# Moving the query products of three token chunks from the first stage of a hybrid layer into its attention stage

**Trace summary.** One profiled execution on the slowest core, in us unless ns is written; L12 is line 12 of the kernel. 1 busy time (PEld: TensorE's weight loads), 2 busy tenths in 40 slices (PEclk: granted clock), 3 DMA queues, 4 the chain that ended last, 5 costly groups with the idle time before them and its releaser, 6 DMA issues.

```text
span 773.0 us, 10546 instructions; the slowest of 8 cores (767.3 to 773.0 us)
## 1 busy us (share of the span) xinstructions
PE 711.9 (92%) x3147; PEld 285.1 (37%) x3147; DVE 408.7 (53%) x444; ACT 418.2 (54%) x527; POOL 144.9 (19%) x120
## 2 busy tenths in 40 slices
PE   3575887999999999999999999999999999999993
PEld 0031332333333333333334444444444444444441
DVE  0041675456656565545554447456435556565567
ACT  1143544999999999999975332222221223223133
POOL 1045320000000000000003341291000323223234
PEclk9986998999999999999999999999999999999997
DMA  8979470011111121100017654450300212221124
GB/s 245 340 222 277 124 216 8 12 44 42 48 41 42 51 67 42 49 14 15 21 58 254 232 213 185 164 190 21 116 0 28 75 65 80 81 83 72 65 83 163
DMA packets 23256, 80.16 MB, mean 104 GB/s; under 512 B 2849, under 2 KB 5409, under 8 KB 21026
## 3 DMA queue, kind: packets, MB, share of 16 engines
q1 hardware_dynamic: 23202, 79.48, 32.0%
HBM read 64.52 MB, written 8.39 MB: 94 GB/s over the span
## 4 chain that ended last, share of the span: by engine, by line
PE 84%; DMA 5%; DVE 4%; issue 2%; SPq 2%; ACT 1%; POOL 1%; DVEq 0%; ACTq 0%; POOLq 0%
PE pb L791 18%; PE pb L847 18%; PE pb L766 16%; PE pb L1074 14%; PE pb L1081 7%; PE pb L1093 5%; DMA xst<-x_t 5%; PE pb L530 2%; PE pb L589 2%; DVE kT L663 1%; DVE st L1130 1%; DVE rr L1126 1%; SPq L314 1%; POOL hxT L396 1%; SPq L232 1%
## 5 line engine op out<-in xcount | busy, mean ns | idle before, releaser
L751 ACT ACTIVATE pt<-pb 128x1024 bf16<-128x1024 f32 x288 | 264.3, 1359 | 7.4 <-PE pb L766 7.4
L766 PE MATMUL pb<-qT,kT 128*128 128x512 bf16 x576 | 170.5, 378 | 1.9 <-DVE qT L681 1.9
L791 PE MATMUL pb<-pt,Vaug 128*128 128x512 bf16 x576 | 170.4, 377 | 0.4 <-ACT pt L751 0.4
L804 DVE RECIPROCAL rden<-pb 64x512 f32<-64x512 f32 x32 | 107.4, 3355 | 93.5 <-PE pb L791 93.5
L847 PE MATMUL pb<-hxT,wbf 128*128 128x512 bf16 x640 | 138.5, 379 | 0.0
L1074 PE MATMUL pb<-hxT,wgt 128*128 128x512 bf16 x512 | 115.7, 379 | 1.9 <-DVE ycv L954 1.9
L847 PEld LDWEIGHTS pb<-hxT,wbf 128*128 128x128 bf16 x640 | 62.5, 98 | 75.8 <-issue 0.5
L766 PEld LDWEIGHTS pb<-qT,kT 128*128 128x128 bf16 x576 | 55.2, 96 | 70.9 <-issue 2.3
L1045 ACT ACTIVATE sgc<-pb 128x512 f32<-128x512 f32 x32 | 19.1, 598 | 104.1 <-PE pb L1074 102.6
L791 PEld LDWEIGHTS pb<-pt,Vaug 128*128 128x128 bf16 x576 | 37.0, 96 | 103.9 <-issue 103.7
L1074 PEld LDWEIGHTS pb<-hxT,wgt 128*128 128x128 bf16 x512 | 50.0, 98 | 62.5 <-issue 2.3
(11 more groups left out here) (103 smaller groups left out, 601.7 us busy)
## 6 DMA issues: line engine op xcount, KB each, us to landing
wst<-w_blk SPq DMA_DIRECT2D x40, 512.0 KB, 4.2
wa<-w_ada SPq DMA_DIRECT2D x8, 1024.0 KB, 17.3
xst<-x_t SPq DMA_DIRECT2D x8, 1024.0 KB, 11.9
wst<-x SPq DMA_DIRECT2D x16, 512.0 KB, 3.3
out<-rr SPq DMA_DIRECT2D x15, 512.0 KB, 2.7
wst<-w_ada SPq DMA_DIRECT2D x8, 512.0 KB, 4.3
rdsw<-rden SPq DMA_DIRECT2D x32, 128.0 KB, 2.2
wst<-w_o SPq DMA_DIRECT2D x8, 512.0 KB, 3.7
```

Source lines behind the costliest of these rows:

```text
L751: act.activation(out=pt[i % 4][:], in_=Sps[i % 3][:], func=AF.Exp, scale=SM_SCALE).then_inc(s_exp, 1)
L766: ins = pe.matmul(Sps[i % 3][:, j * 512:(j + 1) * 512], lhsT=kT[:, h, kt * 128:(kt + 1) * 128], rhs=qT[:, qc, h, :], start=True, stop=True)
L791: ins = pe.matmul(accp[:, hh * 512:(hh + 1) * 512], lhsT=Vaug[:, kt, vbase:vbase + 128], rhs=pt[i % 4][:, j * 512:(j + 1) * 512], start=(k ...
L804: dve.reciprocal(out=rden[r][drow, :], in_=acc[drow, :]).then_inc(s_ad, 1)
```

**Starting point.**

| what | value |
|---|---|
| time, median of 3 | 774.28 us (773.19 to 840.23) |
| profiled execution | 774.04 us, span of its slowest core 773.0 us |
| TensorE (PE) busy | 711.9 us, 92% |
| ScalarE (ACT) busy | 418.2 us, 54% |
| VectorE (DVE) busy | 408.7 us, 53% |
| GpSimd (POOL) busy | 144.9 us, 19% |
| chain that ended last | PE 84%, DMA 5%, DVE 4% |
| first exponential of attention | starts at 132.20 us |

**Computes.**

```python
def _mla_q(cq, q_norm_g, w_uq):
    q = _rms_norm(cq, q_norm_g) @ w_uq          # cq: 256 wide
    q = q.reshape(cq.shape[:-1] + (MLA_HEADS, QK_NOPE + QK_ROPE))
    return q[..., :QK_NOPE], q[..., QK_NOPE:]
...
    hx = x * (1 + scale_x[:, None, :]) + shift_x[:, None, :]
    hc = ctx * (1 + scale_c) + shift_c
    px = _split_proj(hx @ w_in)
    pc = _split_proj(hc @ w_in)
    kn_c, v_c = _mla_kv(pc[5], kv_norm_g, w_ukv)
    kr_c = pc[6]
    kn_x, v_x = _mla_kv(px[5], kv_norm_g, w_ukv)
    kr_x = _axial_rope(px[6], rope_tables)
    qn_x, qr_x = _mla_q(px[4], q_norm_g, w_uq)
    qr_x = _axial_rope(qr_x, rope_tables)
    ...
    att_x = _mla_attend_blocked(qn_x, qr_x, kn_all, kr_all, v_all)   # softmax over 2,304 keys
    y_x = _mixer_out(px, att_x, conv_w, w_out_conv, w_out_mla, w_o)
    x_new = _layer_norm(DEEPNORM_ALPHA * x + gate_x[:, None, :] * y_x, ln_g, ln_b)
```

**Modification.** The query products of chunk 1 stay in the first stage, four heads in each of two later chunks. Those of chunks 2 to 4 (48 matmuls of 512 columns, 24 evictions on VectorE) go into attention: after step 5 of each of the first 24 heads, the products for one head of the next query chunk go into the accumulator bank that this head does not use, and VectorE multiplies them by the rotary table into qT. The normed compressed queries of all chunks are kept. The two accumulator banks now alternate by head. The reciprocal is written straight to the numerators' partitions, which removes the copy of the numerators and 32 DMAs; the terms of the output gate go one to a head and no longer one to a pair. In the first stage the keys come before the sum of the query squares, two weight casts come earlier on ScalarE, the DMA order is changed, and the rotary tables are cut into two smaller ones. The common wait before attention becomes single waits ahead of the first score products.

```diff
-STREAM = [("w", 0), ("w", 1), ("u", 0), ("w", 2), ("w", 3), ("u", 1), ("u", 2)] + [("g", i) for i in range(8)]
+STREAM = [("w", 0), ("w", 1), ("u", 0), ("w", 2), ("w", 3), ("u", 1), ("u", 2)] + [("g", i) for i in range(8)] + [("b", 0)]
...
 UPS = [("sk", 0, 0)]
 for _p in range(1, 6):
+    UPS += [("k", _p - 1, c) for c in range(4)]
     if _p >= 2:
         UPS.append(("sq", _p - 1, 0))
-    UPS += [("k", _p - 1, c) for c in range(4)]
     if _p < 5:
         UPS.append(("sk", _p, 0))
     UPS += [("v", _p - 1, kt) for kt in range(KCH[_p - 1][2], KCH[_p - 1][2] + KCH[_p - 1][3])]
-    if _p >= 2:
-        UPS += [("q", _p - 1, h) for h in range(8)]
+    if _p in (2, 3):
+        UPS += [("q", 1, h) for h in range(4 * _p - 8, 4 * _p - 4)]
...
+    def tab_q(n, h):
+        return tabq[n % 2][:, 0:512] if h % 2 else tabq[n % 2][:, 512:1024]
+
+    def tabq_dma(n):
+        if n >= 2:
+            sp.wait_ge(s_uqe, 8 * (n - 1))
+        sp.dma_start(out=tabq[n % 2][0:64, 0:512], in_=tabq_d[n]).then_inc(s_tq[n], 16)
+        sp.dma_start(out=tabq[n % 2][64:128, 512:1024], in_=tabq_d[n]).then_inc(s_tq[n], 16)
...
         x_dma(0, 0)
         x_dma(0, 1)
+        tabk_dma(0)
         stream_dma(3)
         stream_dma(4)
-        tab_dma(0)
+        x_dma(1, 0)
         stream_dma(5)
+        x_dma(1, 1)
+        tabk_dma(1)
         stream_dma(6)
-        x_dma(1, 0)
-        x_dma(1, 1)
+        tabq_dma(0)
         x_dma(2, 0)
-        tab_dma(1)
+        x_dma(2, 1)
+        tabk_dma(2)
         krot_dma(0)
-        x_dma(2, 1)
         krot_dma(1)
         x_dma(3, 0)
-        tab_dma(2)
         x_dma(3, 1)
+        tabk_dma(3)
         krot_dma(2)
+        tabq_dma(1)
         for u in range(7, 10):
             stream_dma(u)
-        tab_dma(3)
         krot_dma(3)
         krot_dma(4)
...
-        for p in range(6):
-            if p < 5:
-                W = KCH[p][1]
-                if p:
-                    act.wait_ge(*up_mm_count(("sk", p - 1, 0)))
-                square(p, 0, sqk[:, :W], bank(0)[:, :W])
-            if p >= 2:
-                rstd("sq", p - 1, rsq[:], 256.0)
-            if p >= 1:
-                even_keys(p - 1)
-            if p == 1:
-                w_cast(2)
-                w_cast(3)
-            if p < 5:
-                rstd("sk", p, rsk[:, :W], 128.0)
-            if p >= 1:
-                values(p - 1)
-            if 1 <= p < 5:
-                for h in range(2):
-                    if p >= 2:
-                        act.wait_ge(*up_mm_count(("sq", p - 1, 0)))
-                    square(p, 1 + h, sqq[:, h, :], bank(2 + h))
-            if p == 1:
-                scale_up(1)
-                scale_up(2)
+        def square_keys(ci):
+            W = KCH[ci][1]
+            if ci:
+                act.wait_ge(*up_mm_count(("sk", ci - 1, 0)))
+            square(ci, 0, sqk[:, :W], bank(0)[:, :W])
+
+        def square_queries(ci, h):
+            if ci >= 2:
+                act.wait_ge(*up_mm_count(("sq", ci - 1, 0)))
+            square(ci, 1 + h, sqq[:, h, :], bank(2 + h))
+
+        square_keys(0)
+        rstd("sk", 0, rsk[:, :NCTX], 128.0)
+        w_cast(2)
+        w_cast(3)
+        square_keys(1)
+        even_keys(0)
+        rstd("sk", 1, rsk[:], 128.0)
+        values(0)
+        scale_up(1)
+        square_queries(1, 0)
+        square_queries(1, 1)
+        scale_up(2)
+        for ci in range(2, 5):
+            square_keys(ci)
+            even_keys(ci - 1)
+            rstd("sq", ci - 1, rsq[:], 256.0)
+            rstd("sk", ci, rsk[:], 128.0)
+            values(ci - 1)
+            square_queries(ci, 0)
+            square_queries(ci, 1)
+        even_keys(4)
+        rstd("sq", 4, rsq[:], 256.0)
+        values(4)
...
         for ci in range(2, 5):
             compressed(ci, 0)
+            keys(ci - 1)
             sum_queries(ci - 1)
-            keys(ci - 1)
             compressed(ci, 1)
             sum_keys(ci)
             values(ci - 1)
             compressed(ci, 2)
-            queries(ci - 1, range(0, 4))
+            if ci < 4:
+                queries(1, range(4 * ci - 8, 4 * ci - 4))
             compressed(ci, 3)
-            queries(ci - 1, range(4, 8))
+        keys(4)
         sum_queries(4)
-        keys(4)
         values(4)
-        queries(4, range(8))
...
+        def queries(heads):
+            dve.wait_ge(s_pool_const, 11)
+            dve.wait_ge(s_tq[0], 32)
+            for h in heads:
+                dve.wait_ge(s_uqmm, h + 1)
+                dve.tensor_tensor(out=qT[:, 0, h, :], in0=up_bank(("q", 1, h)), in1=tab_q(0, h),
                                   op=ALU.mult).then_inc(s_uqe, 1)
 
         dve.wait_ge(s_px, 2)
         dve.tensor_copy(out=krot[0][64:128, 0:NCTX], in_=bank(1)[64:128, 0:NCTX]).then_inc(s_krc, 1)
         norm_keys(0)
         odd_keys(0)
-        dve.wait_ge(s_pool_const, 11)
         rotary_terms(1)
         norm_keys(1)
         for ci in range(2, 5):
-            norm_queries(ci - 1)
             odd_keys(ci - 1)
             rotary_terms(ci)
+            norm_queries(ci - 1)
             norm_keys(ci)
-            queries(ci - 1)
+            if ci < 4:
+                queries(range(4 * ci - 8, 4 * ci - 4))
+        odd_keys(4)
         norm_queries(4)
-        odd_keys(4)
-        queries(4)
-
-    def join_0(e):
...
+    def acc(g):
+        return accp[:, (g % 2) * 512:(g % 2 + 1) * 512]
+
+    def att_rows(g):
+
+        return (slice(0, 64), slice(64, 128)) if g % 2 == 0 else (slice(64, 128), slice(0, 64))
 
     def sync_1():
-        join_0(sp)
-        sp.dma_start(out=bgate[:], in_=badag_d).then_inc(s_bg, 16)
-        for pr in range(16):
-            for hh in range(2):
-                nrow, drow = att_rows(hh)
-                sp.wait_ge(s_ad, 5 * pr + 2 * hh + 1)
-                sp.dma_start(out=rdsw[pr % 2][nrow, :], in_=rden[pr % 2][drow, :]).then_inc(
-                    s_rdsw[2 * (pr % 2) + hh], 16)
-            if 1 <= pr <= PRE_D1 - 10:
-                stream_dma(9 + pr)
+        tabq_dma(2)
+        for u in range(10, PRE_D1):
+            stream_dma(u)
+        tabq_dma(3)
...
-            if i >= 3:
+            if i == 0:
+                pe.wait_ge(s_ckvn, 5)
+                pe.wait_ge(s_t12, 8)
+                for r, n in ((0, 48), (1, 32), (2, 48), (3, 32)):
+                    pe.wait_ge(s_krl[r], n)
+            elif i == 1:
+                pe.wait_ge(s_cqn, 8)
+            elif i == 2:
+                pe.wait_ge(s_ln, 9)
+                pe.wait_ge(s_kte, 20)
+                pe.wait_ge(s_kto, 20)
+                pe.wait_ge(s_vt, 18)
+            else:
                 pe.wait_ge(s_exp, i - 2)
+            if ktp == 0:
+                if qc == 0:
+                    pe.wait_ge(s_kto if hh else s_kte, 16 + c + 1)
+                pe.wait_ge(s_uqe, 8 * qc + h + 1)
...
+            g = 8 * qc + 2 * c + hh
...
-            pr = qc * 4 + c
-            if ktp == 0 and pr:
-                pe.wait_ge(s_ad, 5 * (pr - 1) + 2 * hh + 2)
+            if ktp == 0 and g >= 2:
+                pe.wait_ge(s_ad, 2 * (g - 1))
+            if ktp == 0 and 1 <= g <= 24:
+                pe.wait_ge(s_uqe, 8 + g)
             pe.wait_ge(s_exp, i + 1)
             vbase = c * 192 + hh * 64
             for j in range(2):
                 kt = 2 * ktp + j
-                ins = pe.matmul(accp[:, hh * 512:(hh + 1) * 512], lhsT=Vaug[:, kt, vbase:vbase + 128],
-                                rhs=pt[i % 4][:, j * 512:(j + 1) * 512], start=(kt == 0), stop=(kt == 17))
+                ins = pe.matmul(acc(g), lhsT=Vaug[:, kt, vbase:vbase + 128], rhs=pt[i % 4][:, j * 512:(j + 1) * 512],
+                                start=(kt == 0), stop=(kt == 17))
             ins.then_inc(s_pv, 1)
+            if ktp == 5 and g < 24:
+                if g:
+                    pe.wait_ge(s_ad, 2 * g)
+                h = g % 8
+                for k in range(2):
+                    ins = pe.matmul(acc(g + 1), lhsT=wuq_bf[:, k, h * 128:(h + 1) * 128],
+                                    rhs=cqn[:, k, (qc + 1) * 512:(qc + 2) * 512], start=(k == 0), stop=(k == 1))
+                ins.then_inc(s_uqmm, 1)
 
     def vector_1():
-        join_0(dve)
-        for pr in range(16):
-            qc, c = divmod(pr, 4)
-            r = pr % 2
-            for hh in range(2):
-                nrow, drow = att_rows(hh)
-                acc = accp[:, hh * 512:(hh + 1) * 512]
-                dve.wait_ge(s_pv, 18 * pr + 9 * hh + 9)
-                dve.reciprocal(out=rden[r][drow, :], in_=acc[drow, :]).then_inc(s_ad, 1)
-                dve.tensor_copy(out=num[r][nrow, :], in_=acc[nrow, :]).then_inc(s_ad, 1)
-            for hh in range(2):
-                dve.wait_ge(s_rdsw[2 * r + hh], 16 * (pr // 2 + 1))
-            dve.wait_ge(s_ad, 5 * pr + 4)
-            dve.tensor_tensor(out=attT[:, c, qc * 512:(qc + 1) * 512], in0=num[r][:], in1=rdsw[r][:],
```

(132 more changed lines are left out.)

3 lines of the change are left out of this document (removed).

**Forecast.** It took attention to be bound by ScalarE, so the end follows the first exponential: about 30 us earlier (9, 8 less 2, 11 and 4), less 1.5 us added in attention, gave 746 us, 736 to 757 in 8 cases of 10.

**Outcome.** Run time went down by 3.3%.

The changed kernel takes 748.37 us (median) against 773.86 us for the kernel before in the same comparison, a ratio of 0.9666 with a 95% interval of 0.9653 to 0.9679. That is 25.5 us less, inside the predicted range of 736 to 757, 2.4 us above the predicted 746. The ratio leaves out the slow executions (840 us before, 880 after) and gives 25.9 us, the figure used from here on.

A forecast was written before the change was run, and what follows sets the result against it.

The forecast's parts named there:

- attention is bound by ScalarE: Attention: 288 exponentials of 0.918 us fill 264.3 us, ScalarE idle 7.4 us only, so the end follows the first exponential.
- chunk 2 would begin about 11 us sooner: First stage: chunk 2's tokens, asked for some 9 us earlier on the sync queue, let it begin about 11 us sooner.
- the later chunks at 9 us together: First stage: chunks 2 to 4 take 12.7, 12.7 and 11 us instead of 15.4 each, saving about 9 us together.
- the last chunk's queries at 8 less 2 us: Between the last chunk's values and attention: its queries cost about 8 us; ScalarE's remaining evictions take back about 2.
- keys first with finer waits at about 4: First stage: finer waits and keys ahead of the sums give about 4 us.
- the queries' term: Query products leaving the first stage: about 9 us in chunks 2 to 4, about 8 after the last values, less about 2.
- 1.5 us for attention: Attention: two query matmuls of 0.43 us fit into TensorE's 0.47 us left a head, with 1.5 us added in all.
- the bank would be free in time: Attention: a reciprocal of 3.36 us and a multiply are done before step 5 wants the accumulator bank.
- The rival in which each insertion stops ScalarE for 1.3 us: Attention: scores held back 1.3 us in 24 heads, 31 us, first stage giving only 8: 797 us; chance of slower 0.02.

**Why the prediction was right.**

The main cause: attention runs at ScalarE's pace for about 263 us wherever it starts, and the first exponential came 26.6 us earlier, at 105.6 instead of 132.2 us. Two parts of the change carry nearly all of it. With the query products alone put back into the first stage the kernel took 762.7 us, so their move is worth 14.8 us of 25.9 (both by the ratios to the kernel before, 0.9857 and 0.9666, times 774 us). With chunk 2's token loads and the two weight casts alone put back it took 758.3 us, 10.0 us more than the changed kernel; in the kernel before, with these two edits alone, the gain was 8.3 us (764.8 against 773.3).

Point by point, as the prediction had them:

- It said that attention is bound by ScalarE and that the end moves with the first exponential. That held. The stretch from first to last exponential is 262.9 us before and 264.1 after, and what lies behind it did not change by more than 1 us.
- It said that chunk 2 would begin about 11 us sooner because the sync queue had stood behind a weight load. Chunk 2's compressed keys and values were done 10.3 us sooner (the next matmul starts at 62.06 instead of 72.34 us), so the size was right, in part by luck: it had the tokens asked for some 9 us earlier, and they were asked for 14.9 us earlier, but the load took 4.5 us longer. The queue stood because the weight's buffer waited for a cast that ScalarE had behind the context's keys. With only the order of the loads put back, and the cast left early, 5.6 of the 10 us were lost; what the order alone does, with the cast late, was not run.
- It priced the later chunks at 9 us together. This term was too large: from chunk 2's keys to the last chunk's keys it is 37.7 us instead of 44.4, 6.8 us. Before, it had taken 15.4 us for each of the three steps, and the last is 13.7; after, it had taken 12.7 us for the first two, and they are 14.3 and 13.4. TensorE now waits 3.3 us for the normed queries, which VectorE makes only after the odd keys and the rotary terms.
- It priced the last chunk's queries at 8 less 2 us, and keys first with finer waits at about 4. From the last keys' product to the first exponential the gain was 8.7 us (14.6 to 5.9), which holds parts of both. With the sums put back ahead of the keys the changed kernel lost 4.3 us, so the term of 4 was about right once the queries had left.
- Its sum was 11 us for the tokens, 15 for the queries (9, 8, less 2) and 4 for order and waits, 30 in all, where 26.6 came. The traces give 10.3 us for the tokens; from there to the first exponential 59.9 us before, 47.9 with the queries moved and the sums still first, 43.5 with the keys first too: 12.0 us for the moved queries (finer waits included) and 4.4 for the order. So the queries' term was the one that was too large, by 3 us. The order is worth this only because the queries left: with all queries back in the first stage and the keys still first, that stretch is 59.9 us again on the slowest core, and 58.3 against 59.6 in the mean of the eight cores. So the parts do not add up: undone one at a time they come to 10.0, 14.8 and 4.3 us, 29.1 in all, against 25.9, an excess that is itself uncertain by about 3 us, but that this stretch shows too.
- It added 1.5 us for attention, since two query matmuls (0.43 us) just fit into the 0.47 us a head that TensorE had left. On the slowest core attention grew by 1.2 us, of which about 0.7 is a slow start of TensorE on that core alone; on the seven others it takes 263.3 to 263.5 us, against 262.7 on most cores before, 0.6 to 0.8 more. The balance is real: with each pair of products run twice attention took 273.7 us, 10.3 more than on those seven cores or 0.43 us a head, and ScalarE stood still 24 times, once for each head with products. The Trainium skill, page "TensorE: Matmul & The Clock Gate", section "Wait — 56ns, not 53.3ns?", gives 215.7 ns from start to start at 512 columns and full clock; the trace agrees with 0.216 us (1.73 us for eight).
- It said that the bank would be free in time, the reciprocal (3.36 us) and its multiply being done before the next head's step 5 wants it. The trace shows no wait of TensorE for it. The reciprocal that writes to the other 64 partitions takes the same 3,355 ns, and the DMA round with its copy is gone.

The rival in which each insertion stops ScalarE for 1.3 us, 31 us in all and 797 us for the kernel, did not come: in the changed kernel ScalarE is idle for 0.5 us in all of attention.

What stays open: the finer waits, the shifted reciprocal and the smaller tables were not tried one by one, nor the new order of the loads with late casts, nor why the new order gains so little while the queries stand in front.

**What to carry to other kernels.**

Where one engine paces a long stage, work of another engine that stands ahead of the stage is nearly free inside it, up to that engine's slack per step: here 0.47 us a head took 0.43 us of products for 0.6 to 0.8 us in total, and a second 0.43 us cost its full 0.43 a head. Read what holds a queue in order: one weight buffer that waited for a cast kept a token load back by 15 us and cost 8 to 10 us at the end. Do not add the gains of parts that act on the same stretch: keys first was worth 4.4 us once the queries had left it, and about 1 us or nothing with them in it.

**What the runs showed of the hardware.**

The length of a record is not its price. The exponentials of the kernel before and of the changed one, minimum, median and maximum ns, then first and last start:

```profile
L751 ACT ACTIVATE pt<-pb x288: 1020/1429/1431, 132.2 to 395.1; 128x1024 bf16<-128x1024 f32 x144
```

```profile
L744 ACT ACTIVATE pt<-pb x288: 1017/1067/1427, 105.6 to 369.7; 128x1024 bf16<-128x1024 f32 x144
```

and those of the changed kernel's last 25 us of attention, where no products go in:

```profile
L744 ACT ACTIVATE pt<-pb x29: 1222/1397/1427, 344.3 to 369.7; 128x1024 bf16<-128x1024 f32 x29
```

The median record falls from 1,429 to 1,067 ns while the 288 exponentials still take 0.92 us each from start to start. On the profiled cores of the kernels without products inside attention the median was 1,426 to 1,429 ns, of those with them 1,067 to 1,072. The record is long where TensorE has time to spare (1,397 ns at the changed kernel's end) and short where it has hardly any. It does not tell which engine paces: the median is 1,067 ns where TensorE holds ScalarE up for 0.3 us in the whole stage, and 1,072 where it does so 24 times, for 8.4 us.

On one core attention opened on a slow TensorE. The windows at its start, changed kernel, profiled core (busy us of each engine and count, granted clock, DMA share, GB/s):

```profile
105.50:109.00 3.50, 3.50 (x10) 1.10 (x9) 0.00 (x0) 3.19 (x5) 0.00 (x0) 0.51 0.00 0
109.00:114.00 5.00, 5.00 (x25) 2.29 (x24) 0.67 (x1) 4.78 (x6) 0.00 (x0) 1.00 0.00 0
```

and core 0 of the same execution, its first window and its exponentials:

```profile
105.50:109.00 3.50, 3.20 (x15) 1.28 (x16) 0.00 (x0) 3.50 (x5) 0.00 (x0) 1.00 0.00 0
```

```profile
L744 ACT ACTIVATE pt<-pb x288: 1019/1072/1427, 104.4 to 367.7; 128x1024 bf16<-128x1024 f32 x144
```

On the profiled core TensorE had waited for the last evictions just before; for 3.5 us the granted clock is 0.51, the 1.2 GHz level, and two matmuls take 0.85 us instead of 0.43. ScalarE was held up 0.3 us by it, and attention takes 264.1 us from first to last exponential. The seven other cores have a granted clock of 1.00 in that window and take 263.3 to 263.5. It is not the change's doing: in the kernel before, one core opens at 0.60 and takes 263.6 us against 262.7 to 262.9 on the others, and with the tokens late one opens at 0.53 and takes 264.1 against 263.3 to 263.4. So such a start costs 0.7 to 0.9 us; what decides on which core it falls is open.

A DMA that is asked for 15 us earlier does not come 15 us earlier. The window of chunk 2's first token load, in the kernel before:

```profile
55.15:63.91 8.76, 3.70 (x18) 1.46 (x15) 1.85 (x3) 5.80 (x9) 0.00 (x0) 0.97 0.84 220
```

and in the changed kernel:

```profile
40.26:53.53 13.27, 7.88 (x32) 3.89 (x32) 5.08 (x10) 5.02 (x10) 7.97 (x10) 1.00 0.99 327
```

While the load is under way the DMA engines are 0.99 busy instead of 0.84 and move 327 GB/s instead of 220; the load takes 4.5 us longer, and its tokens land 10.4 us earlier, not 15.
